# Keys and queries of a core's own tokens by seven products of quarters, in a stage of their own

**Profile.** How to read it: one execution, slowest core, us unless ns; L and a number is a source line. 1 busy time by engine, 2 the same in 40 slices (tenths; PEclk the granted TensorE clock), 3 DMA queues, 4 the chain that set the end, 5 groups by cost and what they waited for, 6 DMA issues and landing times.

```text
span 4456.6 us, 69123 instructions; the slowest of 8 cores (4446.5 to 4456.6 us)
## 1 busy us (share of the span) xinstructions
PE 4356.7 (98%) x22578; PEld 2086.2 (47%) x22578; DVE 2757.2 (62%) x3810; ACT 1546.5 (35%) x2622; POOL 604.4 (14%) x1044
## 2 busy tenths in 40 slices
PE   6999999999999999999999989999999999999999
PEld 3544445454455555555544434444444434444444
DVE  3446661012566666666636878766678887766668
ACT  4534441024455555555532232213021133122120
POOL 0000000000011111111011241111111142111111
PEclk9999999999999999999999999999999999999999
DMA  7551223432466667565456535555567545555554
GB/s 205 171 117 46 65 67 63 97 73 61 99 124 135 127 123 141 126 141 117 93 159 197 181 76 87 89 89 89 86 145 217 180 149 84 87 86 88 89 90 142
DMA packets 243529, 512.67 MB, mean 115 GB/s; under 512 B 98928, under 2 KB 111216, under 8 KB 234480
## 3 DMA queue, kind: packets, MB, share of 16 engines
q0 software_dynamic: 112320, 304.15, 38.1%
q1 hardware_dynamic: 130864, 204.10, 14.8%
HBM read 618.65 MB, written 130.68 MB: 168 GB/s over the span
## 4 chain that ended last, share of the span: by engine, by line
PE 92%; DVE 3%; DMA 2%; issue 2%; ACT 1%; DVEq 0%; ACTq 0%; SPq 0%; POOL 0%; POOLq 0%
PE bank L990 39%; PE bank L897 23%; PE bank L883 11%; PE bank L914 10%; PE bank L1008 2%; PE bank L905 2%; PE bank L931 2%; PE bank L943 2%; DVE tw L796 1%; DMA xt<-xe 1%; DVE acc L1581 1%; PE bank L949 1%; PE bank L861 1%; DMA gt<-gz 0%; DMA tw<-wyc 0%
## 5 line engine op out<-in xcount | busy, mean ns | idle before, releaser
L990 PE MATMUL bank<-H,tw 128*128 128x512 bf16 x4480 | 986.3, 381 | 16.5 <-DVE t L1447 7.2
L990 PE MATMUL bank<-U,tw 128*128 128x512 bf16 x4480 | 975.0, 379 | 18.1 <-ACT s L1156 9.8
L897 PE MATMUL bank<-hO,w 128*128 128x512 bf16 x3968 | 910.9, 380 | 0.0
L990 PEld LDWEIGHTS bank<-H,tw 128*128 128x128 bf16 x4480 | 440.3, 98 | 553.2 <-issue 31.2
L990 PEld LDWEIGHTS bank<-U,tw 128*128 128x128 bf16 x4480 | 436.6, 98 | 551.8 <-issue 28.8
L897 PEld LDWEIGHTS bank<-hO,w 128*128 128x128 bf16 x3968 | 381.4, 98 | 428.8 <-issue 3.3
L796 DVE TENSOR_TENSOR tw<-tw,tw 128x1024 bf16<-128x1024 bf16 x640 | 463.9, 725 | 43.8 <-PE bank L914 6.6
L914 PE MATMUL bank<-hO,w 128*128 128x512 bf16 x2048 | 479.3, 381 | 0.0
L1336 DVE SCALAR_TENSOR_TENSOR kst<-bank,gvec,rb 128x512 bf16<-128x512 f32 (+1 forms) x154 | 293.3, 1904 | 261.2 <-ACT rb L1076 261.2
L1447 DVE TENSOR_TENSOR t<-bank,s 128x512 f32<-128x512 f32 x320 | 218.9, 690 | 273.1 <-PE bank L990 241.4
L1873 POOL DMA_DIRECT2D tw<-w_ff x448 | 236.9, 529 | 1068.4 <-PE bank L990 1067.9
(11 more groups left out here) (129 smaller groups left out, 4183.9 us busy)
## 6 DMA issues: line engine op xcount, KB each, us to landing
tw<-w_ff POOLq DMA_DIRECT2D x448, 256.0 KB, 4.7
w<-w_in POOLq DMA_DIRECT2D x115, 512.0 KB, 7.6
xt<-xe SPq DMA_DIRECT2D x32, 1024.0 KB, 5.9
gz<-zst POOLq DMA_DIRECT2D x128, 256.0 KB, 3.9
gt<-gz SPq DMA_DIRECT2D x32, 1024.0 KB, 10.1
tw<-wdc POOLq DMA_DIRECT2D x96, 256.0 KB, 4.9
vn_a<-vst SPq DMA_DIRECT2D x138, 128.0 KB, 2.1
acc<-xT SPq DMA_DIRECT2D x16, 1024.0 KB, 19.5
```

Of the source, the lines that this page charges most:

```text
L897: mm = eng.matmul(psum[job.bank][:, 0:job.ncols], lhsT=wt[:, 128 * c:128 * c + 128], rhs=rhs, start=c == 0, stop=c == NCH - 1)
L990: mm = eng.matmul(psum[3 * (q.i % 2) + r][:, :], lhsT=wblock(q, wname)[:, 128 * c:128 * c + 128], rhs=src[:, op, c, :], start=first and c ...
```

**Old kernel.**

| what | us |
|---|---|
| time, median of 2 runs (4459.51 and 4758.3) | 4608.9 |
| the profiled execution's time / its span | 4458.1 / 4456.6 |
| TensorE busy | 4356.7 (98%) |
| VectorE busy | 2757.2 (62%) |
| ScalarE busy | 1546.5 (35%) |
| 1560 to 1783 us (attention): TensorE, VectorE, ScalarE busy | 222.55, 147.69, 126.12 of 223 |
| 446 to 669 us (keys): TensorE, VectorE, ScalarE busy | 223.00, 152.20, 110.52 of 223 |

**Computes.**

```python
h = rmsnorm(x, norm1_g)                        # 2048 wide
proj = h @ w_in                                # 15872 columns
qa, ka = rmsnorm(per head of 128), va          # mixer A: 3 groups x 8 heads
# groups (window, dilation): (128, 1), (512, 4), (2048, 16); keys gathered by stride
for g, (window, dilation) in enumerate(DIL_PATTERNS):
    o_g, lse_g = dilated_group(qa[:, :, g], ka[:, :, g], va[:, :, g], slopes_a[g], window, dilation)
o_a = sum(softmax(lse over groups) * o)        # 1024 wide
# mixer B: 16 query heads, 2 key heads, window 128, sinks
o_b = banded_attention(rmsnorm(qb), rmsnorm(kb), vb, slopes_b, 1, 127, sinks)   # 2048 wide
merged = sigmoid(proj_ga) * (o_a @ w_branch_a) + sigmoid(proj_gb) * (o_b @ w_branch_b)
x = x + merged @ w_out
x = x + square(relu(rmsnorm(x) @ w_ff1)) @ w_ff2
```

**Modification.** The 26 key heads' own tokens and the 40 query heads leave their stages and are computed two heads at a time, in 33 pairs of two quads (`p`: token half of each quarter), in a new stage between the values and attention. The halo's keys stay as they were and are spread among the values. Sums of quarters of `hO` are made on VectorE (`tcomb`); the fourth, T1, overwrites a quarter of `hO`, which is saved to memory and restored. Key and query heads are stored to memory (`hst` to `ks`, `qs`); attention loads the queries of a unit two units ahead. Gate tiles are the only projection tiles left in the attention stage: 8 before it, 104 among its 160 steps (4 to 3 in favour of the steps of groups 2 and 3), 16 behind it. The copies of later weights (`cache`) move from the attention steps to the last 56 quads.

```diff
...
-STEPS, NG, TAIL, QLEAD = 160, 128, 20, 6
...
+STEPS, NG, TAIL, LEAD = 160, 128, 16, 8
+def gate_steps():
+    weight = [4 if s % 20 in range(4, 12) else 3 for s in range(STEPS)]
+    total, done, acc, out = sum(weight), 0, 0, []
+    for x in weight:
+        acc += x
+        want = acc * (NG - TAIL - LEAD) // total
+        out.append(want - done)
         done = want
-    jobs = list(first)
-    for q, g in rows:
-        jobs += q + g
-    jobs += [("g", i) for i in range(done, NG)]
-    tiles = []
-    for kind, i in jobs:
-        if (kind, i // 4) not in tiles:
-            tiles.append((kind, i // 4))
-    return tiles, first, rows, jobs
+    return out
...
-    def k_head(self, g, h, piece):
+    def halo_head(self, g, h, piece):
         s = self.nk % 2
         self.nk += 1
-        t, first = 0, True
-        while t < g.ktot:
-            n = min(512, g.ktot - t)
-            if t < g.halo and t + n > g.halo:
-                n = g.halo - t
-            self.proj(piece, g.start + t, n, ("k", g, s, t), g.halo == 128 and t == 0, first=first,
-                      stage_use=self.k_uses[s])
-            first = False
-            t += n
+        for t in range(0, g.halo, 512):
+            self.proj(piece, g.start + t, min(512, g.halo), ("k", g, s, t), first=t == 0, stage_use=self.k_uses[s])
...
+        nk = self.tail.nk
+        f0 = self.nf_halo
+        self.key_banks = list(self.bank_free)
+        self.v_total, self.k_total = list(self.stage_uses), list(self.k_uses)
+        for q in range(nk):
+            self.add("kquad", i=q)
+        for u in range(3):
+            self.add("qload", i=u)
+        for g in (GA0, GA1, GA2, GB):
+            self.add("kload", g=g, i=0)
+            self.add("vload", g=g, i=0)
+        self.add("restore")
+        self.add("esx")
+        self.ring, self.z_slots = 4, 6
...
-            if kind == "q":
-                self.proj(p, TOWN + 512 * (i % 4), 512, ("q", UNITS[i // 4][0], i // 4, 512 * (i % 4)),
-                          first=i % 4 == 0)
-                ev = ("f_mm", self.nf)
-            else:
...
+        per_step = gate_steps()
+        ng = 0
+        for i in range(LEAD):
+            if i in (1, 2):
+                self.add("kend", i=i - 1)
+            elif i in (3, 4):
+                self.add("prep", i=i - 3)
+            job(i)
+            ng += 1
...
-            row, ng = per_step[st]
-            for kind, i in row:
-                job(kind, i)
-            if not row:
-                self.flush()
...
+            for _ in range(per_step[st]):
+                job(ng)
+                ng += 1
...
+PAIRS = []
+for i_ in range(4):
+    for g_ in (GA2, GA0, GA1):
+        PAIRS.append(("k", g_, (2 * i_, 2 * i_ + 1)))
+PAIRS.append(("k", GB, (0, 1)))
+for i_ in range(4):
+    h_ = 2 * i_
+    PAIRS += [("q", GA0, (5 * h_, 5 * h_ + 5)), ("q", GB, (5 * h_ + 3, 5 * h_ + 4)), ("q", GA1, (5 * h_ + 1, 5 * h_ + 6)),
+              ("q", GB, (5 * h_ + 8, 5 * h_ + 9)), ("q", GA2, (5 * h_ + 2, 5 * h_ + 7))]
+NKQ = 2 * len(PAIRS)
...
+        if q.kind == "K":
+            names = [(q.i, "P1")]
+            if q.i:
+                names += [(q.i - 1, "P4"), (q.i - 1, "s22")]
+            names += [(q.i, "P6")] + ([(q.i - 1, "s12")] if q.i else [])
+            names += [(q.i, "P5")] + ([(q.i - 1, "s21")] if q.i else [])
+            names += [(q.i, x) for x in ("P2", "P7", "s11", "P3")]
+            return names + ([(q.i, "P4")] if q.i == NKQ - 1 else [])
...
+        def product(q, name):
+            r, wname, op, first = PRODUCT[name]
...
+            if first:
+                bank_ready(q, r)
+            elif name == "P2":
+                e.wait_ge(S["snap"], q.i + 1)
+            elif name == "P7":
+                e.wait_ge(S["t16"], q.i + 1)
+            elif name == "P3":
+                e.wait_ge(S["t15"], q.i + 1)
+            elif q.kind == "K":
+                e.wait_ge(S["kc"], 3 * q.i + 1)
...
+            for c in range(8):
+                operand_in(e, q, op, c)
+                mm = eng.matmul(psum[3 * (q.i % 2) + r][:, :], lhsT=wblock(q, wname)[:, 128 * c:128 * c + 128],
+                                rhs=operand(q, op, c), start=first and c == 0, stop=c == 7,
+                                skip_group_check=not first)
+            mm.then_inc(S["prod"], 1)
+        def key_sum(q, x):
+            m = 4 * q.i + ("11", "22", "12", "21").index(x)
+            e.wait_ge(S["f_sq"], F0 + m + 1)
+            if m < 2:
+                after(e, plan.key_banks[6 + m])
+                e.wait_ge(S["f_ln"], F0)
+            else:
+                e.wait_ge(S["f_ln"], F0 + m - 1)
+            eng.matmul(psum[6 + m % 2][:, :], lhsT=ones[:], rhs=sq[m % 4][:], start=True,
+                       stop=True).then_inc(S["f_sum"], 1)
...
+        def key_quad(q):
+            if q.i >= 2:
+                e.wait_ge(S["f_out"], F0 + 4 * (q.i - 2) + 4)
+            prod_done(e, q.i, "P1")
+            e.wait_ge(S["x_norm"], 32)
+            eng.copy(out=ks1[q.i % 2][:], in_=psum[3 * (q.i % 2)][:, :]).then_inc(S["snap"], 1)
+            if q.i:
+                o = quads[q.i - 1]
+                key_factor(o, "22")
+                key_square(o, "21")
+                key_factor(o, "12")
+                key_factor(o, "21")
+            key_square(q, "11")
+            key_factor(q, "11")
+            key_square(q, "22")
+            key_square(q, "12")
...
+        def quarter_comb(i):
+            x, part = divmod(i, 4)
+            c = slice(2 * part, 2 * part + 2)
+            d = slice(8 + 2 * part, 10 + 2 * part)
+            b11, b12, b21, b22 = hO[:, c, 0:1024], hO[:, c, 1024:2048], hO[:, d, 0:1024], hO[:, d, 1024:2048]
+            e.wait_ge(S["x_tc0"], 32)
+            e.wait_ge(S["x_tc1"], 32)
+            after(e, plan.far_done)
+            op = ALU.subtract
+            if x == 0:
+                o, a, b = kT[T3][:, c, :], b22, b12
+            elif x == 1:
+                e.wait_ge(S["tcomb"], part + 1)
+                o, a, b, op = kT[T2][:, c, :], kT[T3][:, c, :], b11, ALU.add
+            elif x == 2:
+                e.wait_ge(S["tcomb"], 4 + part + 1)
+                o, a, b = kT[T4][:, c, :], b21, kT[T2][:, c, :]
+            else:
+                after(e, plan.values_done)
+                e.wait_ge(S["hx_out"], 16)
+                e.wait_ge(S["tcomb"], 12)
+                o, a, b = b12, b12, b11
+            eng.tensor_tensor(out=o, in0=a, in1=b, op=op).then_inc(S["tcomb"], 1)
...
+        def key_c21(q):
+            prod_done(e, q.i, "P4")
+            e.wait_ge(S["snap"], q.i + 1)
+            e.wait_ge(S["t15"], q.i + 1)
+            eng.tensor_tensor(out=ks1[q.i % 2][:], in0=key_bank(q, 1), in1=ks1[q.i % 2][:],
+                              op=ALU.add).then_inc(S["kc"], 1)
+        def key_out(q, x):
+            y = ("11", "22", "12", "21").index(x)
+            m = 4 * q.i + y
+            kind, g, heads = PAIRS[q.n]
+            o, t = QUARTER[x]
+            src = {"11": key_bank(q, 0), "22": k15[:], "12": k16[q.i % 2][:], "21": ks1[q.i % 2][:]}[x]
+            r = rb[m % 4][:]
+            slot = 2 * (q.n % 2) + o
+            if kind == "k":
+                gcol = gvec[:, 3:4] if g is GB else gvec[:, 1:2]
+            else:
+                gcol = gvs[:, 2:3] if g is GB else gvs[:, 0:1]
+            e.wait_ge(S["gvs"], 1)
+            e.wait_ge(S["c_small"], 64)
+            e.wait_ge(S["f_rb"], F0 + m + 1)
+            if q.n < 2:
+                after(e, plan.halo_done)
+                after(e, plan.values_done)
+            else:
+                e.wait_ge(S[f"h_out{slot}"], 16 * (q.n // 2))
+            dst = perm(hst[slot], g.d, g.Lq, 1024 * t + 512 * q.p, 512)
+            if g.d > 1:
+                src = src.rearrange("p (u r) -> p u r", r=g.d)
+                r = r.rearrange("p (u r) -> p u r", r=g.d)
+            eng.scalar_tensor_tensor(out=dst, in0=src, scalar=gcol, in1=r, op0=ALU.mult,
+                                     op1=ALU.mult).then_inc(S["f_out"], 1)
+        def key_quad(q):
+            o = quads[q.i - 1] if q.i else None
+            if q.i == 0:
+                for x in range(4):
+                    weight_sum(e, eng, q, x)
+            if o:
+                key_c21(o)
+            e.wait_ge(S["snap"], q.i + 1)
+            prod_done(e, q.i, "P6")
+            if q.i >= 2:
+                e.wait_ge(S["f_out"], F0 + 4 * (q.i - 2) + 3)
+            eng.tensor_tensor(out=k16[q.i % 2][:], in0=key_bank(q, 1), in1=ks1[q.i % 2][:],
+                              op=ALU.add).then_inc(S["t16"], 1)
+            if o:
+                key_out(o, "22")
+                e.wait_ge(S["f_out"], F0 + 4 * o.i + 2)
+            prod_done(e, q.i, "P5")
+            eng.tensor_tensor(out=k15[:], in0=key_bank(q, 2), in1=ks1[q.i % 2][:], op=ALU.add).then_inc(S["t15"], 1)
+            if o:
+                key_out(o, "12")
+                key_out(o, "21")
+            prod_done(e, q.i, "P7")
```

(151 more changed lines are left out.)

471 lines of the change are left out of this document (263 added, 208 removed).

**Predicted.** The prediction took the kernel to be bound by TensorE where the change acts. Its terms summed as 4459 - 114 + 50 + 90 + 10 = 4495 us, with a range of 4395 to 4575.

**Effect.** The edit cost 4.8% of the run time.

| | us |
|---|---|
| before, median of its executions beside the changed kernel | 4460.3 |
| after, median | 4673.0 |
| ratio, 95% interval | 1.0482 [1.0458, 1.0506] |

The kernel is slower by 4.8%, some 210 us.

What follows compares the result with a forecast made beforehand.

Steps and rivals of the forecast that it cites:

- 528 matmuls, 114 us off TensorE: New stage: 66 quads with 3696 matmuls replace 264 tiles with 4224, 528 fewer, taking 114 us off TensorE.
- Attention's empty steps, 1.6 us each, +90 us: Attention: 104 gate tiles for 160 steps leave some 56 without filler, each exposing about 1.6 us: +90 us.
- Quads of the dilated groups' heads, 2 us each, +50 us: New stage: a dilated quad costs VectorE 14.9 us against TensorE's 12.9; most of the 2 us excess shows: +50 us.
- Restoring the hidden tile and loading attention's inputs, +10 us: Start of the attention stage: filling attention's inputs and restoring the hidden tile add 10 us.
- The way to a faster kernel, 4387 us: Attention's empty steps cost 0.4 us each and the new stage's dilated quads hide behind plain ones: 4387 us, no chance given.

**Why the prediction was wrong.**

Predicted were 4495 us and a range of 4395 to 4575; the kernel takes 4673. The saving was right and the three losses were rightly named, but each was sized too small; together they are 337 us where 150 were written. Most of the miss is one term, the attention steps that are left without a projection tile (called empty here): it was put at 90 us and measured 207.

**The main cause of the outcome**, shown: the queries' projection tiles were the filler of attention, and 104 gate tiles do not fill 160 steps. A step without a tile takes 4.02 us for 1.11 us of matmuls, because TensorE, in order, waits for its one bank of values to be read. Putting 896 idle matmuls (193 us at full clock) into these 56 steps left the kernel's time as it was (4660 to 4664 us, against 4667 at best). A second bank each for values and denominators took 90 us off and brought an empty step to 2.85 us; the 1.74 us of waiting that it keeps, partly for the products with the penalties, no run took away.

- **528 matmuls, 114 us off TensorE.** Right. 22050 matmuls stand in place of 22578, and with every output of the new stage written in token order a quad took 12.95 us, 855 for all 66, in place of 969 for the tiles.
- **Attention's empty steps, 1.6 us each, +90 us.** This is the step that failed most; it measured 207. The forecast gave such a step 1.4 us of work, for which it had no row, and an end after 3 to 3.5 us, and took the lower end. Work is 1.11 us by spacing (durations of matmuls overlap), and a step takes 4.02 on average. The chain that the forecast added up, two products with the penalties, their sum and an addition, took 3.0 us in the step read here, as written; what it left out is the way to that chain, 1.5 us from the scores through the exponential. Exposed were 2.9 us per step, 160 us in all. Filled steps were taken as free, but took 5.01 us instead of 4.56, 47 us more, and that term was missing: TensorE hardly idled in them (1.5 us in all), but the granted clock was 0.93 in the stretch, and it was 1.00 when the empty steps were filled, with filled steps at 4.61 us. The Trainium skill, "TensorE: Matmul & The Clock Gate", Part 1, says that the engine's clock is 2.4 GHz when busy and falls to 1.2 GHz when idle; the trace agrees: after pauses of 2.08 and 0.34 us the granted clock was 0.50 in a stretch of 2 us just behind them, and 16 matmuls took 5.30 us, where they take 3.62 at full clock.
- **Quads of the dilated groups' heads, 2 us each, +50 us.** The culprit was right, VectorE's outputs of 2.5 us; the working was not, and the stage lost 85 us. The forecast compared VectorE's work with TensorE's in a quad, 14.9 and 12.9 us. But VectorE was busy only 696 of 940 us; the loss is a late result at one point of an in-order queue, 3.55 us in the second quad of a pair, and behind most pairs 1.5 us in the next quad. With the outputs written in token order, 0.74 us each, which leaves the sorting by residue class out, the stage took 78 us less and the kernel 77.
- **Restoring the hidden tile and loading attention's inputs, +10 us.** The forecast gave no working for it. It was 45 us (73 from the last quad to the first scores, for 8 tiles of 3.44), 42 of them one wait for the restore's 2 MB, which shared the queues with the first keys, values and weights and with the last stores and landed after 42.8 us. Issued ahead of the keys and values it landed after 14.4 us and the steps began 19.5 us earlier; the kernel's gain, 13 us by the medians, is not clear of the noise.
- **The way to a faster kernel, 4387 us**, had the empty steps at 0.4 us each, hidden behind their neighbours, and dilated quads behind plain ones. Empty steps had filled neighbours, but nothing could run ahead of the bank; and two dilated quads stood behind one another in each pair.

In sum: -114 + 207 + 85 + 45 = +223, against 211 between the spans of the two profiled executions. The difference is the last stage, 10 us shorter, and small remainders.

**What to carry to other kernels.**

Before work is taken out of a stage, look at what it fills there. Matmuls between dependent steps hide the way through the other engines, and a step without them costs that whole way: from scores over the exponential and the products to the bank that must be read. Put the steps without filler on a list, write the full cycle from one write of the scarcest bank to the next, and price filled steps at the clock that the pauses leave. And where an in-order engine feeds another, compare the time of each single result with when it is due, not only the sums of work.

**What the runs showed of the hardware.**

- TensorE's matmuls behind the pauses read here, of 2.08 and 2.91 us, were slower: the 8 behind the wait of 2.91 us took 3.19 us instead of 1.89, at a granted clock of 0.57 over 3 us. With empty steps of 4.02 us the granted clock of the stretch was 0.93, with empty steps of 2.85 us 0.98, with none 1.00. Matmuls that nobody reads, 193 us of them at full clock, paid for themselves through the clock and the hidden waits.
- An output of 128x512 in bf16 took 2.5 to 2.7 us on VectorE when its elements went to rows of residues, with a median of 2.50 us for dilation 4 as for 16, and 0.74 to 0.75 us in token order, whether it was read from a bank or from on-chip memory. The Trainium skill, "SBUF — State Buffer", "Door 1: The DMA port swizzle", notes that accesses that cross from one 16-byte line to the next pay a penalty; the factor of about 3.4 here is in keeping with that, but the kernel writes consecutive elements 1024 (dilation 4) and 256 bytes (dilation 16) apart, and no run here tried a stride inside one line.
- A transfer of 2 MB took 42.8 us from issue to landing where it shared the queues at the border of two stages, and the 1 MB of keys beside it 21.3. Issued ahead of the keys and values, the same 2 MB took 14.4 us, and the stores of 0.5 MB behind them 39.2 instead of 26.0.
